# Second mixer: scores and soft part one unit forward, conv norm's first pass between two splits, padding fills at the end

## What was changed

The scores and the soft part of attention group 0 stand before the loop. Those of group i + 1 now stand in iteration i, behind the "lo" of the unit that covers group i's scan and in front of the last plain unit of the iteration; before, they stood at the head of the next iteration. The step conv_back (transposes of the convolution, and on VectorE the norm's statistics and first pass) now stands between "hi" and "lo" of its unit. The branch products begin at fill 30 in place of 32 and the output products at 42 in place of 44; the two padding fills are now 46 and 47 and are given back after a drain behind the stage's hand-over, where fills 30 and 31 had been given back before the branch products.

```diff
--- before.py
+++ after.py
@@ -267,9 +267,9 @@
     step("qk", n_t=4)
     plain()
     out("proj", 4)
+    group("scores", 0)
+    group("soft", 0)
     for i, what in enumerate((("lr", 0), ("proj", 5), ("proj", 6), ("gate", 0))):
-        group("scores", i)
-        group("soft", i)
         take(1)
         unit()
         hi()
@@ -281,6 +281,9 @@
         lo()
         if i == 0:
             plain(1)
+        if i < 3:
+            group("scores", i + 1)
+            group("soft", i + 1)
         plain()
         group("probs_t", i)
     plain()
@@ -311,8 +314,10 @@
     step("gla_merge")
     plain()
     out("gate", 3)
-    plain()
+    unit()
+    hi()
     step("conv_back", n_t=2)
+    lo()
     plain()
     step("conv_root")
     out("gate", 4)
@@ -739,7 +744,7 @@
 
         def mix_fills(f):
 
-            return [[f + (44 + 2 * nb + tt) for nb in range(2)] for tt in range(TT)]
+            return [[f + (42 + 2 * nb + tt) for nb in range(2)] for tt in range(TT)]
 
         def fence(eng):
 
@@ -2042,7 +2047,7 @@
                         for h in range(2):
                             half_is_split(uu, h)
                             for tt in range(TT):
-                                ff = f + (32 + 6 * blk + 2 * j + tt)
+                                ff = f + (30 + 6 * blk + 2 * j + tt)
                                 bank = g_bank[ff.slot(4)] if h else g_wait(ff)
                                 for k in (2 * h, 2 * h + 1):
                                     kk = BRANCH2_CHUNK[j] + k
@@ -2062,7 +2067,7 @@
                     for h in range(2):
                         half_is_split(uu, h)
                         for tt in tts:
-                            ff = f + (44 + 2 * blk + tt)
+                            ff = f + (42 + 2 * blk + tt)
                             bank = g_bank[ff.slot(4)] if half or h else g_wait(ff)
                             for k in (2 * h, 2 * h + 1):
                                 kk = 4 * half + k
@@ -2706,8 +2711,6 @@
                 dve_xt(t + T_AFTER_MIX2, At(16 * DEPTH + 14, (l, XT_LAYER2)), 2, BRANCH[2])
                 split_lo(u + 29, AHEAD + 1)
                 dve.wait_ge(gate2_ready, 6 * l + 6)
-                for pad in (30, 31):
-                    dve.sem_inc(g_free[(f + pad).slot(4)], 1)
                 for blk in range(2):
                     for j, br in enumerate(BRANCH2_ORDER):
                         k = 3 * blk + j
@@ -2716,7 +2719,7 @@
                         unit_is_used(dve, u + (29 + k))
                         fence(dve)
                         for tt in range(TT):
-                            b = (f + (32 + 6 * blk + 2 * j + tt)).slot(4)
+                            b = (f + (30 + 6 * blk + 2 * j + tt)).slot(4)
                             g_ = gate2[:, tt, br * DM + blk * 512:br * DM + blk * 512 + 512]
                             m_ = merged2[:, tt, blk * 512:(blk + 1) * 512]
                             tmp = gla_o[:, tt, :]
@@ -2734,6 +2737,9 @@
                 ahead(u + 36)
                 split_lo(u + 37, AHEAD)
                 hand_over(1, 6, 6, u + 38, mix_y, mix_fills(f), 1.0, 2, (ffn_y, l, 2, second["t"], 20), 2)
+                dve.drain()
+                for pad in (46, 47):
+                    dve.sem_inc(g_free[(f + pad).slot(4)], 1)
 
                 feed_forward(second, 8, 10, 2, 1, None if l == DEPTH - 1 else (ffn_y, l + 1, 0, layer2(l + 1, done)[0]["t"], 0))
```

## The program it belongs to

```python
proj = h @ w_in                       # 7184 columns
# stick-breaking attention, 8 heads of 64
z = einsum('bhqd,bhkd->bhqk', q_blk, k) * scale
log_keep = where(earlier, log_sigmoid(-z), 0.0)
log_stick = cumsum(log_keep, axis=3, reverse=True) - log_keep
w = where(earlier, exp(log_sigmoid(z) + log_stick), 0.0)
out = einsum('bhqk,bhkd->bhqd', w, v)
# conv branch: u = a * sigmoid(g), depthwise convolution of 31 taps, layer norm over 512, silu
yn = (yf - mu) * rsqrt(var + 1e-6) * ln_g + ln_b
# gated linear attention branch, in chunks of 64 (not shown)
branch_d = einsum('bsgw,gwd->bsgd', branches, w_branch)
merged = sum(sigmoid(gate_logits) * branch_d, axis=2)
return merged @ w_out
```

## Baseline

| what | value |
|---|---|
| time, median of 3 | 2397.66 us (2397.62 to 2398.36) |
| profiled execution | 2397.44 us, span 2395.8 us |
| TensorE (PE) busy | 2300.9 us, 96% of the span |
| VectorE (DVE) busy | 1753.8 us, 73% |
| ScalarE (ACT) busy | 1402.0 us, 59% |
| GpSimd (POOL) busy | 235.2 us, 10% |
| chain that ended last | PE 68%, DVE 14%, DVEq 7%, issue 5%, ACT 3% |

### Its profile

One profiled execution on the slowest core, in us unless ns is written; L12 is line 12 of the kernel. 1 busy time (PEld: TensorE's weight loads), 2 busy tenths in 40 slices (PEclk: granted clock), 3 DMA queues, 4 the chain that ended last, 5 costly groups with the idle time before them and its releaser, 6 DMA issues.

```text
span 2395.8 us, 39476 instructions
## 1 busy us (share of the span) xinstructions
PE 2300.9 (96%) x11114; PEld 1875.5 (78%) x11114; DVE 1753.8 (73%) x2348; ACT 1402.0 (59%) x1880; POOL 235.2 (10%) x296
## 2 busy tenths in 40 slices
PE   9998999999998999999999988999999999999998
PEld 7777788878777788877887767788878877777887
DVE  6778888887778888887556888765565568787555
ACT  5653777774653777774445566454454456765444
POOL 0000000000000000000000791000000009800000
PEclk9999999999999999999999999999999999999999
DMA  7444899994444899995555444466555554454652
GB/s 265 130 138 136 308 338 331 346 330 157 132 150 141 300 339 329 346 341 167 186 185 176 149 142 166 158 207 187 184 185 187 183 171 142 152 171 156 211 184 96
DMA packets 277776, 497.32 MB, mean 208 GB/s; under 512 B 20512, under 2 KB 112848, under 8 KB 277632
## 3 DMA queue, kind: packets, MB, share of 16 engines
q1 hardware_dynamic: 273440, 481.60, 60.1%
q0 software_dynamic: 4192, 14.02, 1.9%
HBM read 494.50 MB, written 1.05 MB: 207 GB/s over the span
## 4 chain that ended last, share of the span: by engine, by line
PE 68%; DVE 14%; DVEq 7%; issue 5%; ACT 3%; DMA 2%; ACTq 1%; PEldq 1%; PEld 0%; SPq 0%; POOLq 0%
PE g_bank L599 13%; PE g_bank L601 13%; PE g_bank L600 13%; PE s_bank L601 8%; PE s_bank L599 8%; PE s_bank L600 8%; DVE w_lo L588 5%; DVE conv_y L2577 2%; DVEq L2571 1%; PE t_bank L1712 1%; DMA w_raw<-in_moe_w_down_dram 1%; DVEq L2214 1%; ACT w_hi L583 1%; PE t_bank L1861 1%; DVE row_max L2238 1%
## 5 line engine op out<-in xcount | busy, mean ns | idle before, releaser
L588 DVE TENSOR_TENSOR w_lo<-w_raw,w_hi 128x1024 fp32r<-128x1024 f32 x929 | 1116.9, 1231 | 362.9 <-ACT w_hi L583 337.0
L583 ACT ACTIVATE w_hi<-w_raw 128x1024 fp32r<-128x1024 f32 x929 | 966.2, 1058 | 436.7 <-PE s_bank L601 187.4
L599 PE MATMUL g_bank<-w_hi,xt_hi 128*128 128x512 f32 (+1 forms) x1152 | 461.4, 400 | 20.0 <-DVEq L651 10.8
L601 PE MATMUL g_bank<-w_hi,xt_lo 128*128 128x512 f32 (+1 forms) x1152 | 450.4, 391 | 0.0
L600 PE MATMUL g_bank<-w_lo,xt_hi 128*128 128x512 f32 (+1 forms) x1152 | 450.2, 391 | 0.0
L599 PEld LDWEIGHTS g_bank<-w_hi,xt_hi 128*128 128x128 f32 x1152 | 219.1, 190 | 77.5 <-issue 22.7
L601 PEld LDWEIGHTS g_bank<-w_hi,xt_lo 128*128 128x128 f32 x1152 | 218.9, 190 | 46.1
L599 PE MATMUL s_bank<-w_hi,xt_hi 128*128 128x512 f32 x640 | 252.6, 395 | 0.0
L600 PEld LDWEIGHTS g_bank<-w_lo,xt_hi 128*128 128x128 f32 x1152 | 219.4, 190 | 41.1
L601 PE MATMUL s_bank<-w_hi,xt_lo 128*128 128x512 f32 x640 | 249.7, 390 | 0.0
L600 PE MATMUL s_bank<-w_lo,xt_hi 128*128 128x512 f32 x640 | 249.4, 390 | 0.0
(11 more groups left out here) (339 smaller groups left out, 2702.1 us busy)
## 6 DMA issues: line engine op xcount, KB each, us to landing
w_raw<-in_w_in_dram SPq DMA_DIRECT2D x192, 512.0 KB, 4.6
w_raw<-in_moe_w_gate_dram SPq DMA_DIRECT2D x128, 512.0 KB, 5.3
w_raw<-in_moe_w_up_dram SPq DMA_DIRECT2D x128, 512.0 KB, 5.5
w_raw<-in_moe_w_down_dram SPq DMA_DIRECT2D x128, 512.0 KB, 5.4
w_raw<-in_ffn_w_gate_dram SPq DMA_DIRECT2D x176, 256.0 KB, 2.9
w_raw<-in_ffn_w_up_dram SPq DMA_DIRECT2D x176, 256.0 KB, 3.1
w_raw<-in_ffn_w_down_dram SPq DMA_DIRECT2D x88, 512.0 KB, 3.5
w_raw<-in_w_branch_dram SPq DMA_DIRECT2D x40, 512.0 KB, 4.6
```

What stands on the lines that cost most here:

```text
L583: nc.scalar.activation(half_of(w_hi, u, h), half_of(w_raw, u, h), ACT.Copy).then_inc(hi_ready, 1)
L588: nc.vector.tensor_tensor(half_of(w_lo, u, h), half_of(w_raw, u, h), half_of(w_hi, u, h).bitcast(F32), ALU.subtract).then_inc(lo_ready, 1)
L599: nc.tensor.matmul(dst, a_hi, b_hi, start=first, stop=False)
L601: return nc.tensor.matmul(dst, a_lo, b_hi, start=False, stop=last)
```

## Expected

The prediction took TensorE to bound the kernel, with VectorE setting the pace in the second mixer's attention. Attention's loss less the end's gain, 2 x (14 - 5.6) = 17 us more, gave 2415 us, range 2398 to 2427.

## Measured

Run time stayed within half a per cent, up by 0.5%.

| what | before | after |
|---|---|---|
| time, median of 5 | 2398.36 us (2397.62 to 2400.35) | 2410.87 us (2406.80 to 2411.94) |
| ratio | | 1.005 (95% interval 1.0039 to 1.0062) |
| span of the profiled execution | 2395.8 us | 2408.2 us |
| TensorE busy | 2300.9 us | 2306.2 us |
| VectorE busy | 1753.8 us | 1746.8 us |

The account below looks back on a forecast made before the run.

Parts of the forecast that it names:

- The size of the stall: Second mixer's attention: VectorE idles about 5.2 us more for groups 1 and 3, about 3.9 for group 2, 14 a layer.
- Nothing behind it gives that back: Behind attention: none of the 14 us a layer lost there is recovered, since VectorE stays the slower engine.
- The end: End of the second mixer's stage: earlier norm pass and moved padding together save 5.6 us a layer.
- the bank: Stage's end: the norm's first pass, before the two low splits, frees the transpose bank about 2.3 us earlier.
- the low clock: Stage's end: clock of 0.66 in the 5 us after the bank wait costs some 1.7 us, which goes too.
- the gate eviction: Stage's end: padding at the end takes the gate eviction off the first branch product, 1.6 us.
- The other side: Splits run far enough ahead, scan starts earlier, three waits (20.2 us) and some low clock go: 2376 us; faster, chance 0.2.

## Looking back

### Why the prediction was right

The forecast was 17 us more, a loss of 28 us in attention against a gain of 11 us at the stage's end. Measured: 12.5 us more, 2410.87 us.

**The main cause.** Every engine takes its steps in program order, and the change put ScalarE's soft part of the next attention group (six instructions on the scores) in front of the high split of the weight unit that follows (ScalarE rounds each half of the weights). VectorE's low split, which makes the remainder, needs that high split. So after each of the three moved groups VectorE stood still while ScalarE did the soft part and one half split: 5.63, 4.35 and 5.64 us in the first layer, 15.6 us together. With the soft part moved behind the high split in ScalarE's order, and nothing else altered, the changed kernel takes 2385.86 us and not 2410.87, and the wait after the scores is 0.29 us. In attention VectorE sets the pace, so its idle time is the kernel's: of the 15.6 us, less 2.0 us of small waits that the new order takes away (1.1 us for the soft part, 0.9 us ahead of the taps), 13.6 us are left, and the last group's probabilities are 13.4 us later in the first layer and 13.6 in the second. With the attention part of the change alone, the stage's end left as it was, the kernel took 2417.36 us, 19.7 us more than before.

The Trainium skill, page "PSUM — Partial Sum Buffer", section "Engine vs sequencer instructions", has it that the queues of ScalarE, VectorE and GpSimd are strict first in, first out. The trace agrees: the high split starts at 1372.09 us, right behind the soft part's six instructions.

**The size of the stall: right.** It was forecast as the soft part (4.2 us) plus one half split (1.0 us), 5.2 us for a group of 256 keys and 3.9 for one of 128, or 14 us a layer. Measured 5.63 and 4.35 us, and 13.5 us a layer. What was not forecast is where TensorE meets the delay: mostly at the values product, 21.9 us over both layers, because ScalarE's copy of the probabilities stands behind the soft part as well. With its waits for the probabilities (7.4 us against 9.8) TensorE waits 19.5 us more than before at these two places: the same lateness, only met at another place.

**"Nothing behind it gives that back": wrong, by 4.6 us.** The prediction took the attention's loss to reach the end whole, since VectorE stays the slower engine. Between the end of attention and the end of the linear attention 3.0 us come back in the first layer and 1.6 in the second. The windows view of the kernel before shows that stretch of work in the first layer so (us, TensorE busy, weight loads, VectorE, ScalarE, GpSimd, each with its count, then clock and DMA):

```profile
1410.30:1471.95 61.65, 57.09 (x301) 45.33 (x302) 50.91 (x87) 41.32 (x61) 31.75 (x34) 0.97 0.43 137
```

and the kernel after:

```profile
1423.10:1481.70 58.60, 56.23 (x295) 45.00 (x296) 48.00 (x86) 41.17 (x60) 11.96 (x12) 0.94 0.44 144
```

VectorE needs 48.0 us busy in place of 50.9 for the same steps, while GpSimd is busy for 12.0 us of it and not for 31.8. VectorE's part comes 13 us later, and GpSimd's share of the convolution and its product for the linear attention do not wait for it, so less of the two overlaps. That fits the 3.0 us, but no run isolated it. What the runs do show is that the give-back goes with the stall: the stretch takes 57.9 and 57.2 us in the two layers with the attention part alone, and 60.4 to 60.9 us, as in the kernel before (60.8 and 60.4), in the three kernels without the stall (the stage's end changed alone, the norm's first pass moved alone, and the soft part behind the high split).

**The end: the mechanism right, one term too large.** Forecast were 5.6 us a layer: 2.3 us for the bank (TensorE's wait for a transpose bank that the conv norm's first pass holds), 1.7 for the low clock behind that wait, 1.6 for the gate eviction (its wait at the branch products until ScalarE has emptied a bank of gate values), 11.2 us in all. With the stage's end changed alone (the norm's first pass between the splits, the padding at the end) the kernel took 2389.71 us, 7.9 us less than before, and 9.3 us less by the start times from attention on; in the changed kernel 9.4 us come back over that stretch, of which 1.3 also come with the attention part alone. With the end changed alone the bank wait fell from 5.2 to 0.3 us and the gate wait from 5.2 to 1.8 over both layers, so by about 2.5 and 1.7 us a layer, as forecast. The term that was too large is the low clock: it was counted in both layers and read in one. In the second layer of the kernel before, the 5 us behind the same wait of 2.6 us ran at full clock (columns: us, TensorE busy, weight loads, VectorE, ScalarE, GpSimd, clock, DMA share, GB/s):

```profile
2129.10:2134.10 5.00, 5.00 (x25) 4.11 (x26) 4.79 (x6) 4.81 (x7) 0.00 (x0) 1.00 0.72 250
```

Without that 1.7 us the sum would have been 9.5 us. In the changed kernel, the first layer's end gave 5.3 us and the second's 4.1. The terms are not independent either, as a plain sum takes them to be. With the norm's first pass moved alone, the bank wait fell from 5.2 to 0.3 us over both layers, but the kernel took 2396.16 us against 2397.62, which cannot be told from no difference: in the first layer the gate wait grew from 1.64 to 2.73 us, and the clock of 0.66 that had stood behind the bank wait stood behind the gate wait, and behind the one for the convolution. Only with the padding moved too was there a clear gain. The padding alone was not run.

**The other side.** It was given as 2376 us, if the splits' lead over TensorE had hidden the late ones. The lead did keep TensorE supplied with weights: over both mixers TensorE's waits in the changed kernel have none for a low split (one of 0.2 us before). But it could not help the scan, which stands behind the low splits in VectorE's own order.

The loss is 4.5 us smaller than forecast, and the misses did not all point one way: attention cost 27.0 us and not 28, 4.6 us came back behind it, the span was 0.6 us ahead before attention began, and the shifts show 9.4 us gained from there to the end and not 11.2, which takes 1.8 us off the difference again.

### What to carry to other kernels

Moving work of one engine earlier moves it ahead of other work in that engine's order: ask who waits for the work that is now behind it, and whether that waiter sets the pace. Here the same step one place later, behind the high split, turned 12.5 us of loss into 11.8 us of gain, 7.9 of which the stage's end gives alone. When a wait on the bounding engine is removed, look at the next wait a few us behind it and at the clock behind both; the norm's move brought nothing measurable until the padding was moved with it. And a loss of low clock that was read behind one wait is not one to count for every wait like it: look at each.

### What the runs showed of the hardware

VectorE's two-input instructions took longer beside a busy GpSimd. In the kernel before, the 850 low splits during which GpSimd did nothing took 1.22 us each (1.215 to 1.229); the 66 that had a busy GpSimd beside them for over 80% of their time took 1.32 us in the mean, 1.68 at most. The pair of low splits in the linear attention took 3.91 us in the kernel before, where GpSimd's product (1441.47 us, 3.52 us for two) ran at the same time, and 2.36 us in the kernel after, where that product had ended. The timeline of VectorE before:

```profile
1442.17 3.91 DVE L588 TENSOR_TENSOR w_lo<-w_raw,w_hi 128x1024 fp32r<-128x1024 f32 x2 [3.08 <-ACT w_hi L583]
```

of GpSimd before:

```profile
1441.47 3.52 POOL L1007 TENSOR_TENSOR proj<-proj 128x512 f32<-128x512 f32 x2 [0.30 <-issue]
```

and of VectorE after:

```profile
1453.39 2.36 DVE L593 TENSOR_TENSOR w_lo<-w_raw,w_hi 128x1024 fp32r<-128x1024 f32 x2 [3.08 <-ACT w_hi L588]
```

One by one, the first of GpSimd's two products ran from 1441.47 to 1442.77 us. VectorE's first low split began inside it, at 1442.17, and took 1.68 us, to 1443.85; the second product took 2.27 us, to 1445.00, and the second low split 2.31 us, to 1446.08. In the kernel with the soft part behind the high split, the first low split began 0.08 us behind the start of the product and not 0.70, and took 2.29 us. Both times it ended 1.08 us behind the product's end, and the product took 1.29 us. So here the instruction that came second was held until the first was nearly done, and the first was not slowed.

The Trainium skill, page "SBUF — State Buffer", section "Who interferes with whom", says that a VectorE instruction with two SBUF inputs contends with a GpSimd instruction that reads SBUF; its section "SBUF: two separate sides" adds that the one that comes second is blocked in full. These traces agree with both.

TensorE's clock fell behind some of the waits, and not behind others like them. The windows view of the kernel after, around the second and third of its waits for the values (same columns as above):

```profile
1390.00:1396.00 6.00, 2.29 (x13) 1.62 (x13) 2.30 (x2) 5.24 (x10) 5.37 (x9) 0.96 0.33 109
1396.00:1402.00 6.00, 6.00 (x36) 4.70 (x34) 5.28 (x12) 2.27 (x4) 5.37 (x9) 0.75 0.56 175
1402.00:1408.00 6.00, 6.00 (x30) 4.97 (x29) 3.98 (x5) 2.59 (x6) 5.37 (x8) 1.00 0.33 97
1408.00:1414.00 6.00, 2.99 (x14) 2.14 (x12) 1.24 (x2) 5.47 (x8) 5.07 (x9) 1.00 0.22 79
1414.00:1420.00 6.00, 5.71 (x30) 4.68 (x31) 5.58 (x8) 2.28 (x4) 5.54 (x7) 1.00 0.51 175
```

After 6 us in which TensorE was busy for 2.29, the granted clock was 0.75 of full speed over the next 6 us, a mix of its two levels of 1.2 and 2.4 GHz, and then 1.00 again. After the 6 us in which it was busy for 2.99 us, the clock stayed at 1.00. Behind the bank wait of the kernel before it was the same: 0.66 in the first layer, behind 2.62 us of waiting, and 1.00 in the second, behind 2.61 us.
